# Rotary positions: from a copy and a permutation product to a shuffle of partitions

### What does this kernel compute?

```python
def partial_rope(t, pos):                     # ROPE_DIM = 16, HEAD_DIM = 64
    inv_freq = jnp.exp(-math.log(ROPE_THETA) * jnp.arange(0, ROPE_DIM, 2, dtype=jnp.float32) / ROPE_DIM)
    ang = pos[:, None] * inv_freq[None, :]
    cos, sin = jnp.cos(ang), jnp.sin(ang)
    half = ROPE_DIM // 2
    x1, x2, rest = t[..., :half], t[..., half:ROPE_DIM], t[..., ROPE_DIM:]
    return jnp.concatenate([x1 * cos - x2 * sin, x2 * cos + x1 * sin, rest], axis=-1)

def hybrid_layer(x, norm_mix, w_in, w_out_a, w_out_b, w_out_c, w_o, norm_mlp, w_up, w_down, pos):
    h = rmsnorm(x, norm_mix)
    proj = h @ w_in                           # 1024 x 7680
    q, k, v = ...                             # 24 heads of 64
    q = jnp.concatenate([partial_rope(q[:, :n_rot], pos), q[:, n_rot:]], axis=1)   # n_rot = 18
    k = jnp.concatenate([partial_rope(k[:, :n_rot], pos), k[:, n_rot:]], axis=1)
    ...
```

### What was edited?

VectorE's `stream_shuffle` reads the unit's bank and writes bank 5 or 6 with partitions swapped in groups of eight within each 32; the signs go into the table of sines. The copy to `raw`, the permutation product and its table are gone. VectorE waits for the unit's last product ("used z2") where it waited for the permutation product. The core of the diff:

```diff
-    rot = np.zeros((P, P))
...
-    put("rotate", rot)
...
-            sin[base + half:base + half + 8] = np.sin(ang)
+            sin[base + half:base + half + 8] = np.sin(ang) * (1 if half else -1)
...
+ROTARY_LANES = [i + 8 if i < 8 else i - 8 if i < 16 else i for i in range(32)]
...
-        raw, by_cos = view(20480, 2, 2 * S), view(20480 + 4 * S, 2, S)
+        by_cos = view(20480, 2, S)
...
-                def rotate(n):
-
-                    pe.wait_ge(scalar_done, eng.at(f"z2 out {ROTARY[n]}"))
-                    if n >= 2:
-                        pe.wait_ge(vector_done, eng.at(f"rotated {ROTARY[n - 2]}"))
-                    mm(bank[:, 5 + n % 2], tab("rotate"), raw[:, n % 2, :], start=True, stop=True) \
-                        .then_inc(tensor_done, eng.step(f"rotary {ROTARY[n]}"))
-
                 for p in range(BEFORE_HEADS):
                     z2_unit(p)
-                    if 1 <= p <= len(ROTARY):
-                        rotate(p - 1)
...
-                    if i in ROTARY:
-                        if p >= 2:
-                            act.wait_ge(tensor_done, eng.at(f"rotary {ROTARY[p - 2]}"))
-                        f(raw[:, p % 2], b, ACT.Copy).then_inc(scalar_done, eng.step(f"z2 out {i}"))
-                        return
...
                     round_to("z2", Z2_UNITS[p][1][-1] + 1)
-                    copy_out(p)
+                    if Z2_UNITS[p][0] not in ROTARY:
+                        copy_out(p)
...
                 for n, i in enumerate(ROTARY):
-                    dve.wait_ge(tensor_done, eng.at(f"rotary {i}"))
+                    dve.wait_ge(weights_used, eng.at(f"used z2 {Z2_UNITS[n][1][-1]}"))
...
+                    dve.stream_shuffle(bank[:, 5 + n % 2, 0:t * S], bank[:, n % 4, 0:t * S], ROTARY_LANES) \
+                        .then_inc(vector_done, eng.step())
                     tt(by_cos[:, 0:t], src[:, 0:t], cosb[:, 0:t], ALU.mult) \
                         .then_inc(vector_done, eng.step(None if half else f"by cos {i}"))
+                    dve.wait_ge(vector_done, eng.at())
                     tt(rot[:, 0:t], rot[:, 0:t], sinb[:, 0:t], ALU.mult).then_inc(vector_done, eng.step())
```

### Where does the old version spend its time?

The page is one execution under the profiler, slowest core; times in us unless marked ns, Lnnn a source line. Parts: engine busy times, 40 slices in busy tenths (PEclk is TensorE's granted clock), DMA queues, the critical chain, the costliest instruction groups (busy, mean ns, idle before and its releaser), DMA issues.

```text
span 2111.6 us, 36596 instructions
## 1 busy us (share of the span) xinstructions
PE 2029.1 (96%) x15458; PEld 1945.8 (92%) x15458; DVE 767.0 (36%) x1643; ACT 947.8 (45%) x1487; POOL 1321.6 (63%) x612
## 2 busy tenths in 40 slices
PE   6999997999999999889999999999999999999998
PEld 3999996899999998779999999989999999989998
DVE  3553576352145356734112432133301432133311
ACT  2444454443454445434444345525544345525543
POOL 1877760377877786216787765506886764506885
PEclk8999999999999999999999999999999999999999
DMA  9997650686599775227555543336654543335552
GB/s 326 358 342 252 190 177 20 235 289 197 178 315 349 244 249 179 80 63 258 187 165 168 179 149 112 120 120 190 189 193 131 193 144 109 127 124 180 182 198 81
DMA packets 356788, 398.19 MB, mean 189 GB/s; under 512 B 8984, under 2 KB 318992, under 8 KB 356624
## 3 DMA queue, kind: packets, MB, share of 16 engines
q1 hardware_dynamic: 356464, 395.65, 57.1%
q10 hardware_dynamic: 160, 0.20, 0.1%
HBM read 394.77 MB, written 1.05 MB: 187 GB/s over the span
## 4 chain that ended last, share of the span: by engine, by line
PE 89%; DVE 4%; ACT 3%; SPq 1%; issue 1%; POOL 1%; DMA 1%; DVEq 0%; ACTq 0%
PE bank L706 70%; PE bank L790 5%; PE bank L1112 3%; PE bank L813 1%; PE bank L908 1%; PE bank L942 1%; POOL w_lo L672 1%; SPq L534 1%; PE bank L1076 1%; PE bank L697 1%; DVE arena L1685 1%; DVE bank L1614 1%; ACT arena L1311 1%; PE bank L737 1%; PE bank L741 1%
## 5 line engine op out<-in xcount | busy, mean ns | idle before, releaser
L672 POOL TENSOR_TENSOR w_lo<-ring,w_hi 128x1024 fp32r<-128x1024 f32 (+2 forms) x608 | 1321.4, 2198 | 770.2 <-ACT w_hi L1175 769.9
L706 PE MATMUL bank<-hn,w_hi 128*128 128x256 f32 x2752 | 793.6, 288 | 3.7 <-POOL w_lo L672 3.5
L706 PE MATMUL bank<-hn_lo,w_hi 128*128 128x256 f32 x2752 | 778.4, 283 | 0.0
L706 PE MATMUL bank<-hn,w_lo 128*128 128x256 f32 x2752 | 778.3, 283 | 0.0
L1175 ACT ACTIVATE w_hi<-ring 128x1024 fp32r<-128x1024 f32 (+2 forms) x608 | 576.1, 975 | 373.3 <-PE bank L706 337.1
L706 PEld LDWEIGHTS bank<-hn,w_hi 128*128 128x128 f32 x2752 | 527.5, 192 | 10.5 <-POOL w_lo L672 5.4
L706 PEld LDWEIGHTS bank<-hn_lo,w_hi 128*128 128x128 f32 x2752 | 527.7, 192 | 4.9 <-issue 4.3
L706 PEld LDWEIGHTS bank<-hn,w_lo 128*128 128x128 f32 x2752 | 527.5, 192 | 0.0
L706 PE MATMUL bank<-gated,w_hi 128*128 128x256 f32 x1408 | 249.7, 280 | 0.0
L706 PEld LDWEIGHTS bank<-gated,w_hi 128*128 128x128 f32 x1408 | 215.0, 187 | 0.0
L706 PE MATMUL bank<-gated,w_lo 128*128 128x256 f32 x704 | 196.4, 279 | 0.0
(11 more groups left out here) (199 smaller groups left out, 2241.3 us busy)
## 6 DMA issues: line engine op xcount, KB each, us to landing
ring<-in_ffn_w_in SPq DMA_DIRECT2D x88, 1024.0 KB, 6.7
ring<-in_w_in SPq DMA_DIRECT2D x72, 1024.0 KB, 5.2
arena<-in_ada_w SPq DMA_DIRECT2D x35, 2048.0 KB, 10.4
ring<-in_w_up SPq DMA_DIRECT2D x32, 1024.0 KB, 5.5
ring<-in_w_down SPq DMA_DIRECT2D x32, 1024.0 KB, 5.1
ring<-in_ffn_w_out SPq DMA_DIRECT2D x32, 768.0 KB, 4.7
ring<-in_ffn_w_out SPq DMA_DIRECT2D x32, 640.0 KB, 4.1
ring<-in_w_in SPq DMA_DIRECT2D x16, 512.0 KB, 3.6
```

Of the source, the lines that this page charges most:

```text
L672: pool.tensor_tensor(w_lo[:, q, ks], ring[:, r, k0:k0 + n], w_hi[:, q, ks], ALU.subtract) \
L706: last = mm(out, a, b, start=start and i == 0, stop=stop and i == 2)
```

### What were the times without the change?

| | before |
|---|---|
| time, median of 3 runs | 2115.06 us (2114.36 to 2117.67) |
| the profiled execution: time, span | 2113.42 us, 2111.6 us |
| granted TensorE clock, mean | 0.986 |
| PE busy | 2029.1 us (96%) |
| DVE, ACT, POOL busy | 767.0, 947.8, 1321.6 us (36, 45, 63%) |
| chain that ended last, by engine | PE 89%, DVE 4%, ACT 3%, all others 1% or less |
| of it PE line L706, PE line L1076 | 70%, 1% |

### What happened to the run time?

The edit saved 0.8% of the run time.

| | before | after |
|---|---|---|
| time, median | 2115.06 us | 2098.68 us (2097.57 to 2099.66, 4 runs) |
| ratio to before, 95% interval | | 0.992 (0.9903 to 0.9937) |
| the profiled execution: time, span | 2113.42, 2111.6 us | 2099.31, 2097.5 us |
| PE busy | 2029.1 us | 2016.3 us |
| DVE, ACT, POOL busy | 767.0, 947.8, 1321.6 us | 780.4, 940.2, 1322.4 us |

The medians differ by 16.4 us. The lines of the kernel after are numbered anew: L702 is the split products (L706 before), L668 GpSimd's split (L672), L1921 the shuffle, and L1923 to L1942 VectorE's rotary work.

What follows compares the result with a forecast made beforehand. TensorE was taken to bound the rotated units; 20 x 0.86 = 17.2 us off 2115.06 gave 2097.9 us, with VectorE, GpSimd and weights adding nothing. Predicted: 2098 us, 2095 to 2102 in 8 cases of 10.

Steps and rivals of the forecast that it cites:

- The sum: Rotated units: removing the 0.86 us permutation product for ten units in two layers takes 17.2 us off TensorE's path.
- VectorE keeps up: Rotated units: VectorE's added work, about 4.3 us per query unit and 2.8 us per key unit, fits TensorE's 5.75 us.
- The strongest way to the other side: Rotated units: a shuffle several times dearer than 0.69 us makes VectorE hold the banks and TensorE wait; chance of slower 0.03.
- the 2.9 us at which the prediction let VectorE set the pace: A pair of units leaves 5.8 us for two shuffles; above 2.9 us each, they set the pace.
- Its price for a dearer shuffle: At about 3.9 us each, the 20 shuffles give everything back and the kernel ends at about 2118 us.
- GpSimd and the weights: Rotated units: GpSimd's 4.8 us and 1 MB of weights at 182 GB/s both fit into TensorE's 5.75 us a unit.
- ScalarE's copies: Rotated units: the copies by ScalarE lie off the path; the 17.2 us of gain is TensorE's alone.

### Why was the prediction right?

**The main cause.** The kernel gained 16.4 us because TensorE, which sets the pace in the stage of the rotated units, lost twenty permutation products of 0.86 us each. The proof is a changed kernel with twenty such products put back that nothing waits for and nothing reads: it took 2115.4 us, 1.0005 (0.9996 to 1.0015) of the kernel before, so the whole gain is in their time on TensorE. The same from the other side: the kernel before with the product cut from 512 to 16 columns, and copy and waits kept, gained 12.0 us by itself.

**The sum.** The prediction took 20 x 0.86 = 17.2 us off 2115.06 us and gave 2098 us; measured were 2098.68 us. The two are closer than the sum deserves: 13 later runs of the kernel before had a median of 2114.19 us, and from there the gain is 15.5 us. The traces allow a finer account. From the start of the last scaling of the norm to the first product of the heads the kernel before took 81.41 us in each of the two layers (1152.90 to 1234.31 and 1630.51 to 1711.92 us), and the changed one 73.33 and 73.35 us (1154.95 to 1228.28 and 1624.49 to 1697.84 us). The stage gained 8.08 and 8.06 us, 16.1 us in all, of the 17.2 us forecast. What lies between the two stages kept its length: 396.20 us from the first head of the first layer to the last scaling of the second before, 396.21 us after. The rows of the chains that bound the stage, two for each layer, of the kernel before and then of the changed one (start us, us, what; L1614 and L1596 are the scaling, L908 and L904 the first products of the heads):

```profile
1152.90 0.50 DVE bank L1614
1234.31 1.55 PE bank L908 x8
...
1630.51 0.50 DVE bank L1614
1711.92 1.55 PE bank L908 x8
```

```profile
1154.95 0.50 DVE bank L1596
1228.28 1.55 PE bank L904 x8
...
1624.49 0.50 DVE bank L1596
1697.84 1.55 PE bank L904 x8
```

**What was lost, about 0.5 us a layer.** The first of the ten rotated units is computed inside the norm in front of the stage; the stage itself begins with the second. The starts of the shuffles on VectorE show the end of each unit from the second on. In the timeline of the changed kernel's VectorE (start us, us, instruction):

```profile
1163.94 0.70 DVE L1921 STREAM_SHUFFLE bank<-bank 128x512 f32<-128x512 f32 x1
1170.08 0.70 DVE L1921 STREAM_SHUFFLE bank<-bank 128x512 f32<-128x512 f32 x1
1175.85 0.70 DVE L1921 STREAM_SHUFFLE bank<-bank 128x512 f32<-128x512 f32 x1
1181.61 0.70 DVE L1921 STREAM_SHUFFLE bank<-bank 128x512 f32<-128x512 f32 x1
```

The third unit takes 6.14 us, those behind it 5.76 to 5.77. What its start waited for stands at TensorE's first weight load for it (start us, us, instruction, idle time and its releaser):

```profile
1163.92 0.19 PEld L702 LDWEIGHTS bank<-hn,w_hi 128*128 128x128 f32 x1 [0.32 <-POOL w_lo L668]
```

GpSimd had stood idle for 7.11 us in front of the stage. From 1156.46 us it then needs 7.42 us, to 1163.88, for the whole chunk of the second unit and the first half chunk of the third, and TensorE, whose last product of the second unit starts at 1163.52 us, has to wait. GpSimd works on without a pause for 28.70 us, in the kernel before for 14.47 us. With such permutation products put back on TensorE this wait costs nothing: the shuffles of the second, third and fourth units start 6.60 and 6.61 us apart, as all later ones. So the wait costs about 0.4 us a layer. The other 0.1 us is in the units: 6.61 us before and 5.76 us after differ by 0.85 us, not 0.86. The prediction compared GpSimd and TensorE only for a unit in the steady state and put the head of the stage at nothing. No run made GpSimd start earlier, so whether the 0.4 us can be had back is open.

**VectorE keeps up.** The prediction took the shuffle at 0.69 us, without a row for it, by the nearest operation; it took 0.70 us. The strongest way to the other side was a shuffle several times dearer, which would hold the banks. With each shuffle done four times the kernel took 2100.37 us (2098.50 to 2101.58), which overlaps the changed kernel's runs (2097.57 to 2099.66), and the stage of the first layer, counted from the end of the last scaling, took 72.82 us where the changed kernel took 72.83 us. So 39 us more of VectorE do not show in the stage, and a shuffle twice or three times as dear would not have either. Four shuffles take 2.8 us, just under the 2.9 us at which the prediction let VectorE set the pace; beyond that nothing was run. Its price for a dearer shuffle has a slip: by its own terms 2.9 + 0.86 = 3.8 us each would give everything back, and 3.9 us, its 2118 us, is already slower than before. The Trainium skill, page "VectorE: DVE Perf Modes", section "The perf-mode tier table (the rule you actually need)", gives the shuffle about 2400 ns for 2048 elements and the lowest mode wherever its operands lie. The trace, with float32 in PSUM on both sides, agrees with the time: 432 ns for 256 columns and 699 for 512 are 1.04 ns a column and 165 ns fixed, by which 2048 would take about 2300 ns, an estimate.

**GpSimd and the weights.** The prediction held that 2 x 2.39 = 4.8 us of GpSimd and 1 MB of weights fit into a unit of 5.75 us. They did: 2395 ns for each subtraction, 227 GB/s, and units of 5.76 us. Only at the head of the stage did TensorE wait for GpSimd, as above.

**ScalarE's copies.** The prediction put them off the path. They are still in the kernel whose product was cut to 16 columns, and its units came down from 6.61 to 5.97 us. No run took the copies away alone.

**Two profiled executions differ by less than the medians.** Their spans differ by 14.1 us, though the stages gained 16.1 us. The other 2 us are lost before the change acts: in the first layer the last scaling of block two's norm begins at 1152.90 us before and at 1154.95 us after, and of these 2.05 us 1.90 are there already at the first long run of split products (54.80 and 56.70 us). The windows of TensorE's granted clock, first of the kernel before, then of the changed one (length, busy us of PE, PEld, DVE, ACT, POOL, clock, DMA share, GB/s), show where:

```profile
20.00:40.00 20.00, 14.30 (x51) 5.13 (x49) 8.12 (x19) 2.59 (x3) 4.65 (x2) 0.83 0.99 337
40.00:60.00 20.00, 18.31 (x118) 15.25 (x117) 7.55 (x18) 10.80 (x16) 7.55 (x4) 0.91 1.04 366
```

```profile
20.00:40.00 20.00, 14.06 (x48) 4.96 (x46) 8.13 (x19) 2.59 (x3) 4.66 (x2) 0.75 0.99 337
40.00:60.00 20.00, 18.31 (x104) 14.47 (x103) 7.55 (x18) 10.18 (x16) 6.45 (x3) 0.82 0.98 349
```

While the first weights come in, TensorE has gaps (14.30 and 14.06 us busy of 20), and the mean granted clock lies between its two levels of 1.2 and 2.4 GHz in both executions, but lower in the one after: 0.75 and 0.82 against 0.83 and 0.91. The change is not needed for that: in the profiled execution of the kernel before with its product cut to 16 columns these clocks are 0.75 and 0.82 too, and the split products begin at 56.90 us. One execution of each kernel is no comparison of such starts; a later stage is compared by its own length, not by its times from the start.

### What carries over to other kernels?

Where the chain of waits is one engine without a gap, an instruction of that engine costs its full time even if nobody waits for it, and moving it to an engine with idle time gains nearly that: here 16.1 us of twenty times 0.86 us. Before such a move, add up the receiving engine's work for one round of the buffers and compare it with the round's length; here VectorE's 4.3 us and 2.8 us for a pair of units, against twice 5.75 us of TensorE, left enough room even for a fourfold shuffle. An instruction that goes away on the bottleneck also takes breathing time from the engine that feeds it, so look at the head of the stage, where the feeder starts with a backlog; here that cost about 0.4 us a layer.

### What did the runs show of the hardware?

- A shuffle of 128x512 float32 from PSUM to PSUM took 699 ns, and the `LOAD_MASK_SELECT` in front of each 14 ns. A `tensor_tensor` product from and to a bank took the same 699 ns in the same kernel.
- The permutation product of 512 columns in plain float32 shows as two matmul records and cost 0.86 us on the chain, while a pair of the split products (`fp32r`) of 256 columns takes 2 x 0.12 = 0.24 us: 5.75 us for 48. For as many columns the plain product, with its start, takes 3.6 times as long.
- A plain product of 16 columns still made a unit 0.22 us longer (5.97 against 5.75 us), a quarter of what one of 512 did.
